# The first norm of an encoder kernel: squares kept apart, one pass of column sums, the root by log and exp, a broadcast from repeated columns

### What does this kernel compute?

```python
def _rmsnorm(x, gain):
    y = xf * lax.rsqrt(jnp.mean(xf * xf, axis=-1, keepdims=True) + EPS)
    return (y * gain.astype(jnp.float32)).astype(x.dtype)

def _modulate(h, shift, scale):
    return h * (1 + scale[:, None, :]) + shift[:, None, :]

# reference(): x is 1 x 1024 x 1024 float32
    c_act = jax.nn.silu(c)
    for l in range(DEPTH):                       # DEPTH = 2
        sh1, sc1, g1, sh2, sc2, g2 = jnp.split(c_act @ ada_w[l] + ada_b[l], 6, axis=-1)
        h = _modulate(_rmsnorm(x, norm_mix[l]), sh1, sc1)
        y = mixer(h)                             # l = 0: gated recurrence; l = 1: window attention
        x = x + g1[:, None, :] * y
        h = _modulate(_rmsnorm(x, norm_mlp[l]), sh2, sc2)
        x = x + g2[:, None, :] * (jnp.square(jax.nn.relu(h @ mlp_w1[l])) @ mlp_w2[l])
```

### What was edited?

Squares go to eight buffers of their own (`squares8`, in the room of `h`), made before the sigmoid of the conditioning row, whose transfer is moved behind x. VectorE adds all eight into one, the last add in two halves of the tokens. TensorE makes one pass of column sums. ScalarE takes the root as exp(-0.5 ln(...)), and VectorE refines it in three small steps (`refine`, which was there for other norms and now serves this one too). TensorE broadcasts it with eight products of a column repeated 128 times and the identity, upper half of the tokens first; scaling, the high part of the first block and the first products follow by halves. The wait for the column sums ahead of modulation tile 14 is gone.

```diff
--- before.py
+++ after.py
@@ -177,7 +177,7 @@
         rz, rt = sb("rz", [P, OWN]), sb("rt", [P, OWN])
         z_row_c = nc.alloc_sbuf_tensor_at("z_row_c", [P, BANK], f32, offset=int(norm_at))
         stat = sb("stat", [P, 8, 16])
-        inv8, halves = stat[:, 0, 0:TILES], stat[:, 1, 0:TILES]
+        inv8, inv_z, inv_t = (stat[:, i, 0:TILES] for i in range(3))
         ZONE_KB = 62
         zone = sb("zone", [P, ZONE_KB * KB // 4])
         z_at = nc.sbuf_base - ZONE_KB * KB
@@ -192,9 +192,9 @@
         x_all = in_zone("x_all", 0, [P, KT, T])
         rb_all = in_zone("rb_all", 32, [P, T])
         sq_all = in_zone("sq_all", 36, [P, 2, T])
-        diag8 = in_zone("diag8", 36, [P, TILES, P])
         hf_all = in_zone("hf_all", 44, [P, 2, T])
         ada_z = in_zone("ada_z", 52, [P, 2, D])
+        squares8 = in_h("squares8", 0, [P, KT, T])
         ada_h = in_h("ada_h", 32, [P, 8, D])
 
         kt_b = in_zone("kt_b", 0, [P, TILES - 1, BANK])
@@ -281,8 +281,8 @@
         hi_done, lo_done, w_free = sem("hi_done"), sem("lo_done"), sem("w_free")
         set_done, c_sig, c_done = sem("set_done"), sem("c_sig"), sem("c_done")
         ada_done, mod_done, gain_done = sem("ada_done"), sem("mod_done"), sem("gain_done")
-        sq_done, sq_sum, sq_used, sums_done, ms_done, rb_done = (
-            sem(n) for n in ("sq_done", "sq_sum", "sq_used", "sums_done", "ms_done", "rb_done"))
+        sq_done, sq_sum, sums_done, ms_done, inv_done, rb_done = (
+            sem(n) for n in ("sq_done", "sq_sum", "sums_done", "ms_done", "inv_done", "rb_done"))
         xn_done, hf_done, hhi_done, h_ready = (sem(n) for n in ("xn_done", "hf_done", "hhi_done", "h_ready"))
         z_ready, lf_done, lnk_done = (sem(n) for n in ("z_ready", "lf_done", "lnk_done"))
         sp_step = [sem(f"sp_step{i}") for i in range(BATCH)]
@@ -410,10 +410,6 @@
         def halo_bank(g):
             return bank[4 * g + 3]
 
-        def square_place(k):
-
-            return (sq_all[:, 0, :], sq_all[:, 1, :], rb_all[:, :], hf_all[:, 1, :])[k % 4]
-
         def ada_ring(a):
 
             s = a % ADA_SLOTS if a < ADA_FIRST else ada_slot(a)
@@ -438,7 +434,7 @@
         def first_lo(eng, k):
 
             eng.wait_ge(hf_done, k + 1)
-            eng.wait_ge(hhi_done, k + 1)
+            eng.wait_ge(hhi_done, k + 2)
             eng.tensor_tensor(h[:, k, 1, :], hf_all[:, k % 2, :], h[:, k, 0, :].bitcast(f32), ALU.subtract)\
                .then_inc(h_ready, 1)
 
@@ -468,15 +464,13 @@
                     eng.dma_start(place[:, :, :], weights[u:u + n].rearrange("u p n -> p u n")).then_inc(extra_in[i], 16)
                     u += n
 
-            eng.dma_start(cact[:, 0, :], cbc_in).then_inc(tables_in, 16)
             for k in range(KT):
                 eng.dma_start(x_all[:, k, :], xT[k]).then_inc(x_in[k], 16)
+            eng.dma_start(cact[:, 0, :], cbc_in).then_inc(tables_in, 16)
             eng.dma_start(vecs[:, :], cols).then_inc(cols_in, 16)
             for a in range(ADA_FIRST):
                 if a == 0:
                     eng.dma_start(consts[:, :], consts_in).then_inc(const_in, 16)
-                if a == 14:
-                    eng.wait_ge(sums_done, 1)
                 if a in (2, 4, 8, 12):
                     unit((2, 4, 8, 12).index(a))
                 first_ada(a)
@@ -501,13 +495,8 @@
         @block.gpsimd
         def _(eng):
             eng.memset(ones_m[:, :], 1.0).then_inc(ones_set, 1)
-            eng.memset(halves, -0.5)
             eng.memset(minus_half[:, :], -0.5).then_inc(set_done, 1)
             eng.memset(eps[:, :], EPS).then_inc(set_done, 1)
-
-            eng.wait_ge(ms_done, 1)
-            eng.wait_ge(set_done, 2)
-            eng.tensor_tensor(inv8, inv8, halves, ALU.pow).then_inc(set_done, 1)
 
             def own_start():
 
@@ -557,30 +546,39 @@
                     nxt[0] += 1
 
             eng.preload_act_table_set("sigmoid_and_others")
+            for k in range(KT):
+                eng.wait_ge(x_in[k], 16)
+                eng.activation(squares8[:, k, :], x_all[:, k, :], ACT.Square).then_inc(sq_done, 1)
             eng.wait_ge(tables_in, 16)
             eng.activation(hf_all[:, 0, :], cact[:, 0, :], ACT.Sigmoid).then_inc(c_sig, 1)
             eng.preload_act_table_set("natural_log_exp_and_others")
-            for k in range(KT):
-                eng.wait_ge(x_in[k], 16)
-                wait(eng, sq_sum if k % 2 else sq_used, k // 2 - 1)
-                eng.activation(square_place(k), x_all[:, k, :], ACT.Square).then_inc(sq_done, 1)
             eng.wait_ge(set_done, 2)
             eng.wait_ge(sums_done, 1)
-            eng.activation(inv8, bank[0][:, 0:TILES], ACT.Identity, bias=eps[:, :], scale=1.0 / D).then_inc(ms_done, 1)
+            eng.activation(inv8, bank[0][:, 0:TILES], ACT.Ln, bias=eps[:, :], scale=1.0 / D).then_inc(ms_done, 1)
+            eng.wait_ge(ms_done, 1)
+            eng.activation(inv8, inv8, ACT.Exp, scale=-0.5).then_inc(ms_done, 1)
+            eng.wait_ge(ms_done, 2)
+            eng.activation(inv_z, inv8, ACT.Copy, scale=-0.5 / D).then_inc(ms_done, 1)
             hi_upto(0)
+
+            def first_hi(k, half):
+
+                eng.activation(h[:, k, 0, half], x_all[:, k, half], ACT.Identity,
+                               bias=mod(SH1, k), scale=gain[:, 0, k:k + 1]).then_inc(hhi_done, 1)
 
             for k in range(KT):
                 if k % 2:
                     hi_upto((k + 1) // 2)
                 eng.wait_ge(first_gain, k + 1)
-                wait(eng, xn_done, k + 1)
                 wait(eng, h_ready, k - 1)
-                eng.activation(h[:, k, 0, :], x_all[:, k, :], ACT.Identity,
-                               bias=mod(SH1, k), scale=gain[:, 0, k:k + 1]).then_inc(hhi_done, 1)
                 if k == 0:
-
-                    eng.wait_ge(sums_done, 2)
+                    for i, half in enumerate((slice(T // 2, T), slice(0, T // 2))):
+                        eng.wait_ge(xn_done, i + 1)
+                        first_hi(0, half)
                     eng.activation(rb_all[:, :], banks2[3][:, :], ACT.Copy).then_inc(rb_done, 1)
+                else:
+                    eng.wait_ge(xn_done, k + 2)
+                    first_hi(k, slice(0, T))
                 eng.activation(hf_all[:, k % 2, :], x_all[:, k, :], ACT.Identity,
                                bias=mod(SH1, k), scale=gain[:, 0, k:k + 1]).then_inc(hf_done, 1)
             hi_upto(PARTS["i0"] + 3)
@@ -958,28 +956,30 @@
                     eng.wait_ge(*z_ready)
                 eng.scalar_tensor_tensor(out=y, in0=t, scalar=3.0 * n, in1=z, op0=ALU.subtract, op1=ALU.mult).then_inc(done, 1)
 
+            for k in range(1, KT - 1):
+                eng.wait_ge(sq_done, k + 1)
+                wait(eng, sq_sum, k - 1)
+                eng.tensor_tensor(squares8[:, 0, :], squares8[:, 0, :], squares8[:, k, :], ALU.add).then_inc(sq_sum, 1)
+            eng.wait_ge(sq_done, KT)
+            eng.wait_ge(sq_sum, KT - 2)
+            for half in (slice(T // 2, T), slice(0, T // 2)):
+                eng.tensor_tensor(squares8[:, 0, half], squares8[:, 0, half], squares8[:, KT - 1, half], ALU.add)\
+                   .then_inc(sq_sum, 1)
             eng.wait_ge(c_sig, 1)
             eng.tensor_tensor(cact[:, 0, :], cact[:, 0, :], hf_all[:, 0, :], ALU.mult).then_inc(c_done, 1)
-            for i in range(KT // 2):
-                eng.wait_ge(sq_done, 2 * i + 2)
-                eng.tensor_tensor(square_place(2 * i), square_place(2 * i), square_place(2 * i + 1), ALU.add).then_inc(sq_sum, 1)
 
             def scaled(k):
                 if k == 1:
                     eng.wait_ge(rb_done, 1)
-                eng.tensor_tensor(x_all[:, k, :], x_all[:, k, :], rb_all[:, :] if k else banks2[3][:, :], ALU.mult)\
-                   .then_inc(xn_done, 1)
-
-            eng.wait_ge(const_in, 16)
-            eng.wait_ge(set_done, 3)
-            eng.tensor_tensor(diag8[:, :, :], ident.rearrange("p (o n) -> p o n", o=1).broadcast_to([P, TILES, P]),
-                              inv8.rearrange("p (k o) -> p k o", o=1).broadcast_to([P, TILES, P]), ALU.mult)\
-               .then_inc(diag_done, 1)
+                eng.tensor_tensor(x_all[:, k, :], x_all[:, k, :], rb_all[:, :], ALU.mult).then_inc(xn_done, 1)
+
+            refine(bank[0][:, 0:TILES], D, inv8, inv_z, inv_t, (ms_done, 2), inv_done, 0, (ms_done, 3))
             eng.wait_ge(c_done, 1)
             eng.wait_ge(cols_in, 16)
             first_modulation(0)
-            eng.wait_ge(sums_done, 2)
-            scaled(0)
+            for i, half in enumerate((slice(T // 2, T), slice(0, T // 2))):
+                eng.wait_ge(sums_done, i + 2)
+                eng.tensor_tensor(x_all[:, 0, half], x_all[:, 0, half], banks2[3][:, half], ALU.mult).then_inc(xn_done, 1)
             lo_upto(0)
             first_modulation(1)
             for k in range(KT):
@@ -1371,16 +1371,18 @@
 
 
             eng.wait_ge(ones_set, 1)
-            for k in range(KT // 2):
```

(23 more changed lines are left out.)

### What does the profiler show before the change?

How to read it: one execution, slowest core, us unless ns; L and a number is a source line. 1 busy time by engine, 2 the same in 40 slices (tenths; PEclk the granted TensorE clock), 3 DMA queues, 4 the chain that set the end, 5 groups by cost and what they waited for, 6 DMA issues and landing times.

```text
span 744.5 us, 9715 instructions; the slowest of 8 cores (727.0 to 744.5 us)
## 1 busy us (share of the span) xinstructions
PE 661.2 (89%) x3556; PEld 575.7 (77%) x3556; DVE 578.8 (78%) x932; ACT 384.5 (52%) x583; POOL 61.8 (8%) x114
## 2 busy tenths in 40 slices
PE   3699999989999859889689999999969789799995
PEld 3578778867788758878679999999957577588784
DVE  2599868876978669985597999878886835799895
ACT  5355851334511738322475666554456725688772
POOL 0001003211133012000000000011110000000000
PEclk9999999999999989989798999999979758799998
DMA  8997409974799899510172777899983964499820
GB/s 262 334 303 225 155 29 293 337 252 155 202 313 340 260 312 313 174 57 1 42 227 98 230 228 230 255 313 324 334 280 115 310 225 142 156 332 334 335 86 28
DMA packets 45631, 166.44 MB, mean 224 GB/s; under 512 B 4960, under 2 KB 5088, under 8 KB 45584
## 3 DMA queue, kind: packets, MB, share of 16 engines
q1 hardware_dynamic: 31424, 114.18, 47.2%
q0 software_dynamic: 14160, 51.65, 21.2%
HBM read 165.28 MB, written 0.52 MB: 223 GB/s over the span
## 4 chain that ended last, share of the span: by engine, by line
PE 38%; issue 29%; DVE 17%; DMA 11%; ACT 3%; POOL 1%; POOLq 0%; SPq 0%; DVEq 0%; ACTq 0%
PE bank L1370 38%; DMA ada_raw<-in_ada 5%; DVE w_lo L908 4%; DMA raw<-in_ada 3%; DVE ada_raw L915 2%; DMA raw<-in_weights 2%; DVE e_b L1057 1%; DVE h L442 1%; DVE x_all L970 1%; DVE raw L915 1%; DMA x_all<-in_xT 1%; DVE ada_h L915 1%; DVE a_own L1097 1%; ACT w_hi L556 0%; DVE ada_z L915 0%
## 5 line engine op out<-in xcount | busy, mean ns | idle before, releaser
L908 DVE TENSOR_TENSOR w_lo<-raw,w_hi 128x1024 fp32r<-128x1024 f32 x176 | 210.6, 1220 | 16.3 <-ACT w_hi L556 14.5
L1370 PE MATMUL bank<-w_hi,h 128*128 128x512 f32 x640 | 209.2, 410 | 5.2 <-ACT h L578 2.7
L556 ACT ACTIVATE w_hi<-raw 128x1024 fp32r<-128x1024 f32 x176 | 184.3, 1057 | 40.2 <-PE bank L1370 23.6
L1370 PEld LDWEIGHTS bank<-w_hi,h 128*128 128x128 f32 x640 | 120.7, 192 | 40.2 <-issue 13.4
L1370 PE MATMUL bank<-w_lo,h 128*128 128x512 f32 x320 | 125.9, 397 | 0.0
L915 DVE CUSTOM_DVE_ANT_0 ada_raw<-ada_raw,cact 128x1024 f32<-128x1024 f32 x66 | 79.5, 1220 | 24.2 <-DMA ada_raw<-in_ada 23.7
L1370 PE MATMUL bank<-hl,w_hi 128*128 128x384 f32 x288 | 88.5, 376 | 8.5 <-DVE hl L1177 8.5
L1370 PE MATMUL bank<-hid,w_hi 128*128 128x384 f32 x256 | 73.8, 362 | 1.4 <-DVE w_lo L908 1.4
L1370 PE MATMUL bank<-hl,w_lo 128*128 128x192 f32 x288 | 74.5, 259 | 0.0
L1370 PEld LDWEIGHTS bank<-w_lo,h 128*128 128x128 f32 x320 | 61.3, 192 | 13.8
L1370 PEld LDWEIGHTS bank<-hl,w_hi 128*128 128x128 f32 x288 | 56.3, 196 | 10.7 <-issue 9.2
(11 more groups left out here) (234 smaller groups left out, 1023.3 us busy)
## 6 DMA issues: line engine op xcount, KB each, us to landing
raw<-in_weights SPq DMA_DIRECT2D x176, 512.0 KB, 6.5
ada_raw<-in_ada POOLq DMA_DIRECT2D x63, 512.0 KB, 7.9
raw<-in_ada POOLq DMA_DIRECT2D x33, 512.0 KB, 7.7
x_all<-in_xT SPq DMA_DIRECT2D x8, 512.0 KB, 10.7
ada_h<-in_ada SPq DMA_DIRECT2D x8, 512.0 KB, 18.6
raw_h<-in_weights SPq DMA_DIRECT2D x1, 2560.0 KB, 14.9
ada_raw<-in_ada SPq DMA_DIRECT2D x3, 512.0 KB, 17.5
ada_raw<-in_weights SPq DMA_DIRECT2D x1, 1536.0 KB, 19.0
```

The lines of the kernel that those rows point to most:

```text
L556: eng.activation(w_hi[:, v % SPLIT, :], raw_place(v), ACT.Copy).then_inc(hi_done, 1)
L908: eng.tensor_tensor(w_lo[:, v % SPLIT, :], raw_place(v), w_hi[:, v % SPLIT, :].bitcast(f32), ALU.subtract).then_inc(lo_done, 1)
L1370: return eng.matmul(o, a, b, start=start, stop=stop, skip_group_check=loose)
```

### How long did it take before?

| what | value |
|---|---|
| time, median of 3 runs (lowest, highest) | 746.72 us (743.74, 762.98) |
| profiled execution, its own time | 746.29 us |
| its span, slowest core (fastest core) | 744.5 us (727.0) |
| PE busy | 661.2 us (89%) |
| DVE busy | 578.8 us (78%) |
| ACT busy | 384.5 us (52%) |
| POOL busy | 61.8 us (8%) |
| moved by DMA | 166.44 MB, mean 224 GB/s |
| DMA rate in the first of 40 slices (18.6 us each) | 262 GB/s |

### What was predicted before the run?

To 77 us a serial start, then VectorE, bounds the kernel; x, squares, sums, root, broadcast and scaling now end at 28.6 us, not 34.5, so 746.7 less 5.9 is 740.8; predicted 741.0 us, range 736.5 to 746.0.

### What happened to the run time?

The edit saved 0.5% of the run time.

The kernel after took 743.75 us (median of 20 runs) against 745.74 us for the kernel before (20 runs). In some executions of every kernel one die runs at a lower clock and the time is 7 us and more above the rest; such executions are left out of every ratio here, and such dies (those with a core whose mean clock is under 0.93) out of every mean span. The ratio is 0.995 with an interval of 0.9931 to 0.9969, so the change is worth 3.7 us (0.5% of 745.7), between 2.3 and 5.1.

What follows compares the result with a forecast made beforehand.

Steps and rivals of the forecast that it cites:

- The length of the new start: Serial start up to the first scaled token block: forecast to end at 28.6 us, 5.9 us before 34.5.
- the last add in halves: VectorE, end of the squares' sum: a square (1.04) and a half add (0.6) end near 19.2 us.
- one pass of sums: TensorE column sums after the last add: one pass of 3.5 us, ending at 22.7 us.
- root and refinement: After the column sums: log and exp (estimated 0.6 us) and refinement (0.8) end at 24.1 us.
- the broadcast to 27.9: Broadcast of the root after refinement: 3.79 us, ending at 27.9 us.
- the scaling to 28.6: Second half of the first block's scaling, after the broadcast: 0.65 us, ending at 28.6 us.
- x near 17 us: Start of the chain: eight blocks of x (4.2 MB), ahead of the conditioning row, landed near 17 us.
- The account of what is removed: Serial start: three of four column-sum passes (two took 7.00 us), GpSimd power (1.66) and the diagonal go.
- the tail: Between column sums and broadcast: the GpSimd power (1.66 us) and the VectorE diagonal are removed.
- I expect the shift to be carried to the end: 746.7 less 5.9: From first scaled block to kernel end: the whole 5.9 us gain survives, giving 740.8 us.
- The rival on the other side: Weight and modulation transfers, saturated early and at 210 to 275 us, swallow 6 us, ending near 750; no separate chance given.

### Why was the prediction right in direction and too large?

**The main cause.** The kernel became faster because its serial start became 5.7 us shorter: the first scaled block, and with it VectorE's full queue, comes at 28.9 us instead of 34.6 us in the mean of the eight cores. Undoing one part at a time gives each one's share. The old root and broadcast (power on GpSimd 1.65 us, diagonal 1.23 us) put back alone cost 2.5 us, the conditioning row put back ahead of x 1.9 us, the halves 1.3 us, and the three more passes of column sums 1.2 us; these add up to 6.9 us, more than the 5.7 of all together. At the end 3.7 us (2.3 to 5.1) of 745.7 are measured, and 5.3 us (standard error 0.5) in the mean span of single cores, which is the time from the first to the last instruction of a core, averaged over cores and executions.

**The length of the new start was right.** The prediction put the end of the scaling at 28.6 us, 5.9 us before 34.5. Its ends held: the last add in halves 19.2 us foretold, 19.2 measured on the same core; one pass of sums 22.7 and 22.9; root and refinement to 24.1 and 24.1; the broadcast to 27.9 and 28.0; the scaling to 28.6 and 28.7. One term of it is missing: x near 17 us, a square of 1.04 and a half add of 0.6 make 18.6 us and not the 19.2 that the sum goes on with. Measured, the square of the last block of x started at 17.35 us, the half add at 18.49, and it took 0.70 us; so the 19.2 was met in part by luck.

**The account of what is removed was right for the tail and wrong for the passes.** It named three passes of 3.5 us first. A kernel like the one after but with four passes, out of eight buffers, starts only 1.2 us later: TensorE sums from 10.07 to 24.03 us without a gap, while x is still arriving. The time of the sums came down because x came sooner (the row moved behind it, alone, gave 1.7 us in the kernel before) and only then because passes went. The sum was not hurt, since it was taken from the arrival of x and not from passes saved.

**The step that failed is the last one, "I expect the shift to be carried to the end: 746.7 less 5.9".** The measured change is 3.7 us, and its interval ends at 5.1. From 5.9 to 3.7 it goes like this. First, the start gained 5.7 us, not 5.9. Second, the halves cost some of it back: TensorE, ahead of VectorE, rests 2.0 to 2.9 us before 40 us, and during that rest or shortly behind it its granted clock falls on seven of the eight cores. On the three where it stays at half for about 6 us (0.54 over 7 us on one), the gate stage (its part from 72 to 102 us) takes 1.3 to 1.4 us longer, 0.5 us in the mean of eight. In the kernel without the halves no core has that rest, and the stage takes 29.7 us on all eight. The rest and the fall stand side by side in the traces; the rest by itself was not tried. The Trainium skill says, in "TensorE: Matmul & The Clock Gate", section "HAM oscillation — how this bites in real kernels", that waits for data let the clock of TensorE fall to half, so that the next products start slowly; the trace agrees, with 17 products in 7 us on such a core against 29 on one without the rest. Third, what was left at 102 us, 5.2 us, did arrive at the end of the single cores: their mean span fell by 5.3 us (standard error 0.5). Kernel by kernel the mean span of single cores fell about as much as the start: by 1.6 us with the row's move alone (start 1.7 us earlier), 3.0 for the change with the old root (3.2), 4.2 without the halves (4.5), 4.7 with four passes (4.5), 5.3 for the whole change (5.7); only the change with the row ahead of x, 2.4 against 3.8, falls out. Fourth, from 5.3 us in the single cores to 3.7 us in the slowest 1.6 us are missing, and that is the largest amount.

**What stays open.** The cause of these 1.6 us is not known. The slowest core's span went from a mean of 743.7 us (16 executions) to 739.4 (11), 4.3 us, well within the interval of 2.3 to 5.1. Whether the slowest core really gains less than the others, or these executions happened so, the runs do not tell. Nor do they tell whether the halves are worth anything at the end: without them the ratio is 0.9947 (0.9916 to 0.9978) against 0.995, and the mean span of single cores is 1.1 us longer (standard error 0.7).

**The rival on the other side did not happen.** The prediction's rival was that transfers would not come earlier and would swallow the gain, to end near 750 us. They came earlier with the rest: in the stretch from 34 to 78 us of core 4 the DMA moved 277 GB/s instead of 248, and from 78 to 110 us 99 instead of 92, so there was room.

### What carries over to other kernels?

Ahead of a stage bound by one engine, work out what arrives last and count only the steps behind it: three passes of 3.55 us were worth 1.2 us because data was still on its way, while a small power and a diagonal, 2.9 us on paper, were worth 2.5 us. A transfer that nobody needs first (here 512 KB) belongs behind those on the chain. Handing TensorE its first work early, by halves, moved the start by 1.3 us, but its next work was set by VectorE: it rested, its clock fell, and 0.5 us was paid back. And the sum of a chain tells how much sooner a core starts; what the slowest of eight cores makes of it has to be measured.

### What did the runs show of the hardware?

- The granted clock in the profile's rows does not show all slow time. In the three kernels without halves TensorE rests 2.74 us ahead of its first 128x512 products, and on all 24 cores these run 0.43 us apart from at most 1.3 us behind the rest on, later ones 0.23 us apart; the column shows half clock on 10 of them and stands at 1.00 on 14. The distance between successive products of one shape is the surer sign. The Trainium skill, "TensorE: Matmul & The Clock Gate", section "What's actually happening", says that an idle TensorE runs at 1.2 GHz until it has been busy; the 0.43 us agree, the clock column of 1.00 does not.
- Column sums with one moving column cost as much as products with 128: 16 records took 3.55 us (one column) and 3.77 us (128 columns, the broadcast).
- The mean clock of a core and its span go together: a fit over 556 cores of the seven kernels, each against the means of its own kernel, gives about 5.4 us of span for 0.010 of mean clock, as much as the whole change.
